# Loading 156 weight pieces as 78 transfers of 2 MB instead of 156 of 1 MB, with rows of 16 KB

## The chip, the cores and the metric

The kernel runs on all 8 cores of one Trainium2 chip. Every core runs the same program on its own share of the rows, and reads its own copy of the weights. The metric is the device time of the slowest core in microseconds.

## The reference, cut to what matters

One step of a decoder layer: a token-mixing sub-layer and a gated MLP, each between two RMSNorms. The rows are few (256 prompt positions and 8 sequences of 8 positions), the weights are large, in float32: `w_in` 2048 x 4352, `w_out` 2048 x 2048, `ffn_up` 2048 x 11264, `ffn_down` 5632 x 2048.

```python
def conv_ffn(x, prev, up, cw, cb, down):
    a = x @ up
    gate, val = jnp.split(a, 2, axis=-1)
    gc, new = causal_conv(gate, prev, cw)
    h = jax.nn.gelu(gc + cb, approximate=True) * val
    return h @ down, new

def block(x, ...):
    h = rmsnorm(x, g_mix_pre)
    p = h @ w_in
    ...
    mix = jnp.concatenate([ya, yb, yc], axis=-1) @ w_out
    x = x + rmsnorm(mix, g_mix_post)
    f, new_ffn = conv_ffn(rmsnorm(x, g_ffn_pre), ffn_prev, ffn_up, ffn_conv_w, ffn_conv_b, ffn_down)
    x = x + rmsnorm(f, g_ffn_post)
```

## The kernel before

The weights are cut into 182 pieces of 128 x 2048 float32 (1 MB): 0 to 33 are `w_in`, 34 to 49 `w_out`, 50 to 137 `w_up` (11 chunks of 4 gate and 4 value pieces), 138 to 181 `w_down`. Each core streams all of them once, in this order, since its few rows are the stationary operand of every matmul.

A piece passes through four engines. SP issues its load into one of `RAW` = 8 slots of `raw` (`load`, L310 and L311), after a wait until DVE has finished the piece that held the slot (`lo_done`). ACT copies it to `w_hi` in fp32r (L619, 8 slots) once its slot's semaphore `landed` says that all 16 DMA engines have delivered. DVE subtracts, `w_lo` = `raw` - `w_hi` (L856, 3 slots), and raises `lo_done`, which frees the raw slot. PE multiplies with both halves (L358 and L359) and raises `piece_used`, which frees the other two. Each engine takes its instructions in the order in which they are written: ACT's and DVE's other work (gate and value rows, convolution, GELU, the halves of h) stands between certain pieces of that sequence.

In HBM the 128 rows of 8 KB of a piece are stored in another order than the partitions: row j*32 + g belongs to partition 4*g + j (`GROUP` = 4), so that neighbouring partitions read 256 KB apart. The last five pieces (`FINE` = 177 and up) are loaded in column parts of 4 KB and 2 KB per row, to shorten the tail.

```python
def load(p):
    if p >= RAW:
        sp.wait_ge(lo_done, p - RAW + 1)
    sp.dma_start(raw[:, p % RAW, :],
                 interleaved(p)).then_inc(landed[p % RAW], 16)
```

Between the out projection (last piece 49) and the up projection there is a seam: x must be normed and turned (PE L513) before piece 50 can be used.

Of the kernel before, what the change touches and what calls it, by code (L numbers as in the profile page):

```python
# [28 lines left out]
P = 128  # L29
# [30 lines left out]
PIECE = KQ * C  # L60
# [12 lines left out]
P_OUT = IN_CHUNKS * KQ + 2  # L73
P_UP = P_OUT + ND * KQ
P_DOWN = P_UP + 2 * NU * KQ
PIECES = P_DOWN + ND * NU
# [5 lines left out]
HC = C // 2  # L82
NB = ND + 1
RAW, HI, LO = 8, 4, 3
GROUP = 4


V_PRE, V_FFN, V_NORM = 0, KD, 2 * KD
# [16 lines left out]
def build():  # L105
    nc = bass.Bass("TRN2", target_bir_lowering=False)

    def given(name, shape):
        return nc.dram_tensor(name, shape, F32, kind="ExternalInput").ap()
# [1 line left out]
    def result(name, shape):  # L111
        return nc.dram_tensor(name, shape, F32, kind="ExternalOutput").ap()

    w_in = given("w_in", [P_OUT, P, PIECE])
    w_out = given("w_out", [P_UP - P_OUT, P, PIECE])
    w_up = given("w_up", [P_DOWN - P_UP, P, PIECE])
    w_down = given("w_down", [PIECES - P_DOWN, P, PIECE])
    x_t = given("x_t", [P, KD * NM])
    xx_t = given("xx_t", [P, KD * NX])
    vecs_d = given("vecs", [P, V_ALL])  # L120
# [17 lines left out]
    def weights(p):  # L138
        for src, first in ((w_down, P_DOWN), (w_up, P_UP), (w_out, P_OUT), (w_in, 0)):
            if p >= first:  # L140
                return src[p - first]

    def interleaved(p):

        return weights(p).rearrange("(j g) c -> g j c", j=GROUP)


    at = {}
# [16 lines left out]
    def sb(name, shape, where=None, plus=0, dt=F32):  # L165
        return nc.alloc_sbuf_tensor_at(name, shape, dt, offset=at[where or name] + 32 * -(-plus // 8))

    raw = sb("raw", [P, RAW, PIECE])
# [57 lines left out]
    with ExitStack() as ctx:  # L226
        def sem(name):
            return ctx.enter_context(nc.semaphore(name))
# [4 lines left out]
        landed = [sem(f"landed{i}") for i in range(RAW)]  # L233
        part_landed = [sem(f"part_landed{i}") for i in range(len(PARTS))]
        hi_done, lo_done, piece_used = sem("hi_done"), sem("lo_done"), sem("piece_used")
# [43 lines left out]
        def part_cols(part):  # L279

            a, n = PARTS[part]
            return slice(a * C, (a + n) * C)
# [22 lines left out]
        @block.sync  # L305
        def _(sp):
            def load(p):

                if p >= RAW:
                    sp.wait_ge(lo_done, p - RAW + 1)  # L310
                sp.dma_start(raw[:, p % RAW, :],  # L311
                             interleaved(p)).then_inc(landed[p % RAW], 16)

            sp.dma_start(xt[:, :, :].rearrange("p k t -> p (k t)"), x_t).then_inc(xt_in, 16)
            sp.dma_start(vecs[:, :], vecs_d).then_inc(vecs_in, 16)
            for p in range(2):
                load(p)
            sp.dma_start(xxt[:, :, :].rearrange("p k t -> p (k t)"), xx_t).then_inc(xxt_in, 16)
            load(2)
            sp.dma_start(consts[0:NX, 0:K_Z], consts_d[0:NX, 0:K_Z]).then_inc(consts_in, 16)  # L320
            sp.dma_start(consts[0:SR, K_Z:K_ALL], consts_d[0:SR, K_Z:K_ALL]).then_inc(consts_in, 16)
            for p in range(3, 9):
                load(p)

            sp.wait_ge(x_summed, 1)
            sp.dma_start(p_sb[NM:NM + PH, X0:X0 + POOL_W], pool_hist).then_inc(pool_hist_in, 16)
            sp.dma_start(ws[0:LOW, 0, :, :].rearrange("p h q -> p (h q)"), ws_d[0:LOW, :]).then_inc(ws_in, 16)
            sp.dma_start(ws[0:NX, 1, :, :].rearrange("p h q -> p (h q)"), ws_d[LOW:LOW + NX, :]).then_inc(ws_in, 16)
            sp.dma_start(bias_row[:, :], bias_d).then_inc(bias_in, 16)
            sp.dma_start(norm_rows[32:MR, :], sgu_norm.to_broadcast([MR - 32, SGU_W])).then_inc(norm_in, 16)  # L330
            for p in range(9, 20):
                load(p)

            sp.wait_ge(early_lo, 2)
            sp.dma_start(z_sb[NM:NM + CH, :], conv_hist).then_inc(conv_hist_in, 16)
            for p in range(20, FINE):
                load(p)
            for p in range(FINE, PIECES):
                sp.wait_ge(lo_done, p - RAW + 1)
                for part in PARTS_OF[p - FINE]:  # L340
                    o = part_cols(part)
                    sp.dma_start(raw[:, p % RAW, o],
                                 interleaved(p)[:, :, o]).then_inc(part_landed[part], 16)
            for n in range(ND):
                sp.wait_ge(y_done, n + 1)
                sp.dma_start(y_out[:, n * C:(n + 1) * C], f_sum[:, n * C:(n + 1) * C]).then_inc(y_stored, 16)
            sp.wait_ge(y_stored, 16 * ND)
            sp.wait_ge(stored, 16 * 3)
            sp.wait_ge(xa_stored, 16 * 3)
# [261 lines left out]
        def _(act):  # L611
            def split(first, last):

                for p in range(first, last + 1):
                    act.wait_ge(landed[p % RAW], 16 * (p // RAW + 1))

                    if p >= HI:
                        act.wait_ge(piece_used, p - HI + 1)
                    act.activation(w_hi[:, p % HI, :], raw[:, p % RAW, :], ACT.Copy).then_inc(hi_done, 1)  # L619
# [18 lines left out]
            act.wait_ge(gained, 1)  # L638
            act.activation(a1[:, :, 0:NM], xg[:, :, :], ACT.Copy).then_inc(early_hi, 1)
            split(0, 1)  # L640
            root(M_X, 1, SM, 1)
            act.wait_ge(xxt_in, 16)
            act.activation(sq_x[:, :, :], xxt[:, :, :], ACT.Square).then_inc(x_squared, 1)
            split(2, 2)
            act.wait_ge(gained, 2)
            act.activation(ax_hi[:, :, :], xxt[:, :, :], ACT.Copy).then_inc(early_hi, 1)
# [26 lines left out]
            for n in range(ND):  # L673
                split(n + 3, n + 3)
                x_rows(n)
# [711 lines left out]
```

## Time and profile before

| | |
|---|---|
| median of the runs | 592.18 us |
| the profiled execution's own time | 593.28 us |
| its span (slowest core, 3) | 591.7 us; the eight cores 589.2 to 591.7 us |
| PE, DVE, ACT busy | 460.6, 486.8, 403.2 us |
| moved by DMA | 193.87 MB, mean 328 GB/s over the span |
| weights' queue (q1), share of 16 engines | 96.5% |
| mean granted TensorE clock, dies | 0.926 and 0.932 |

A busy time is the union of an engine's instructions. The share of a DMA queue is the time that its packets took, over 16 engines times the span; a packet that waits for memory counts as busy. Times on the timeline are from the span's start.

### The profile page before, as it was taken

What the parts mean: (1) busy time and instruction counts of PE and PEld (TensorE: products, weight loads), DVE (VectorE), ACT (ScalarE), POOL (GpSimd) and SP (SyncE); (2) the same over time, 40 slices, a digit from 0 to 9 for tenths busy, and PEclk for the clock granted to TensorE, in tenths of its full rate; (3) what the DMA queues carried; (4) which work ended last, traced back from release to release, by engine and by line L of the source; (5) the groups of instructions that cost most, each with busy time, mean ns of one, the idle gap of its engine ahead of it and who ended that gap; (6) DMA issues with size and microseconds to landing.
All of it is one profiled execution on the core that took longest, in us unless ns stands there. A gap on an engine that the chain in (4) does not pass through costs nothing.

```text
span 591.7 us, 6739 instructions; the slowest of 8 cores (589.2 to 591.7 us)
## 1 busy us (share of the span) xinstructions
PE 460.6 (78%) x2012; PEld 331.8 (56%) x2012; DVE 486.8 (82%) x465; ACT 403.2 (68%) x320; POOL 12.2 (2%) x28
## 2 busy tenths in 40 slices
PE   4799989888774977979779787697776886666774
PEld 4577857665443655656546555465554544444573
DVE  2766798999789999898898978889788877787886
ACT  4765785867786778667676676666766776666673
POOL 2020000100000000000000000000000000000000
PEclk9989987989995989779788898988989999999998
DMA  8999999999999999999999999999999999999991
GB/s 241 332 332 331 345 339 342 341 329 342 332 348 341 344 339 337 326 351 337 346 341 329 340 347 339 342 343 333 343 344 337 339 339 336 326 346 344 337 283 40
DMA packets 28999, 193.87 MB, mean 328 GB/s; under 512 B 3576, under 2 KB 3849, under 8 KB 6308
## 3 DMA queue, kind: packets, MB, share of 16 engines
q1 hardware_dynamic: 28660, 193.24, 96.5%
q8 instruction: 17, 0.28, 0.2%
q0 software_dynamic: 304, 0.21, 0.1%
q14 instruction: 18, 0.15, 0.1%
HBM read 192.85 MB, written 0.58 MB: 327 GB/s over the span
## 4 chain that ended last, share of the span: by engine, by line
DMA 48%; DVE 17%; PE 14%; issue 11%; ACT 8%; DVEq 1%; SPq 0%; ACTq 0%
DMA raw<-w_down 20%; DMA raw<-w_up 20%; DVE w_lo L856 12%; ACT w_hi L619 6%; DMA raw<-w_in 5%; PE acc L358 5%; PE acc L359 4%; DMA raw<-w_out 3%; DVE gate_y L1110 1%; PE acc L393 1%; PE acc L395 1%; PE acc L394 1%; DVE gate_y L1108 1%; PE tp L358 1%; DVE x L1055 0%
## 5 line engine op out<-in xcount | busy, mean ns | idle before, releaser
L856 DVE TENSOR_TENSOR w_lo<-raw,w_hi 128x2048 fp32r<-128x2048 f32 x177 | 401.0, 2289 | 78.8 <-ACT w_hi L619 50.9
L619 ACT ACTIVATE w_hi<-raw 128x2048 fp32r<-128x2048 f32 x177 | 335.5, 1911 | 118.0 <-DMA raw<-w_up 41.5
L358 PE MATMUL acc<-w_hi,mix 128*112 128x512 f32 x416 | 182.4, 439 | 58.3 <-DVE w_lo L856 57.4
L359 PE MATMUL acc<-w_lo,mix 128*112 128x512 f32 x416 | 175.9, 423 | 0.0
L358 PEld LDWEIGHTS acc<-w_hi,mix 128*112 128x112 f32 x416 | 79.9, 192 | 104.4 <-issue 81.7
L359 PEld LDWEIGHTS acc<-w_lo,mix 128*112 128x112 f32 x416 | 80.3, 193 | 22.8
L358 PE MATMUL acc<-w_hi,h_st 128*112 128x512 f32 (+1 forms) x176 | 65.2, 380 | 35.4 <-DVE w_lo L856 34.6
L358 PE MATMUL acc<-w_hi,a 128*122 128x512 f32 (+1 forms) x144 | 61.3, 428 | 10.3 <-DVE w_lo L856 10.3
L359 PE MATMUL acc<-w_lo,h_st 128*112 128x512 f32 (+1 forms) x176 | 62.5, 365 | 0.0
L358 PEld LDWEIGHTS acc<-w_hi,h_st 128*112 128x112 f32 x176 | 30.7, 174 | 56.1 <-issue 50.2
L359 PE MATMUL acc<-w_lo,a 128*122 128x512 f32 (+1 forms) x144 | 59.7, 417 | 0.0
L358 PEld LDWEIGHTS acc<-w_hi,a 128*122 128x122 f32 x144 | 29.9, 208 | 19.9 <-issue 13.8
L359 PEld LDWEIGHTS acc<-w_lo,h_st 128*112 128x112 f32 x176 | 30.8, 175 | 5.6
L359 PEld LDWEIGHTS acc<-w_lo,a 128*122 128x122 f32 x144 | 30.0, 209 | 5.4
L773 ACT ACTIVATE gate_sb<-acc,small 112x512 f32<-112x512 f32 x11 | 7.6, 689 | 28.4 <-PE acc L359 26.3
L1110 DVE SCALAR_TENSOR_TENSOR gate_y<-tp,vecs_sb,gate_y 128x43 f32<-128x43 f32 x88 | 17.0, 256 | 2.3
L365 PE MATMUL tp<-ones,sq_m 128*122 128x1 f32 x32 | 6.7, 345 | 8.8 <-ACT sq_m L637 8.8
L865 DVE TENSOR_TENSOR w_lo<-raw,w_hi 128x512 fp32r<-128x512 f32 (+1 forms) x14 | 12.1, 915 | 1.1 <-ACT w_hi L632 1.0
L632 ACT ACTIVATE w_hi<-raw 128x512 fp32r<-128x512 f32 (+1 forms) x14 | 10.8, 808 | 3.1 <-DMA raw<-w_down 3.1
L358 PE MATMUL tp<-w_hi,h_st 128*112 128x256 f32 x44 | 11.7, 298 | 1.2 <-DVE w_lo L865 1.2
L548 PEld LDWEIGHTS tp<-consts_sb,val_sb 112*128 112x128 f32 x88 | 11.5, 191 | 1.1
L539 PEld LDWEIGHTS tp<-consts_sb,gate_sb 112*128 112x128 f32 x88 | 11.5, 191 | 1.1
(146 smaller groups left out, 284.6 us busy)
## 6 DMA issues: line engine op xcount, KB each, us to landing
raw<-w_up SPq DMA_DIRECT2D x88, 1024.0 KB, 18.7
raw<-w_down SPq DMA_DIRECT2D x39, 1024.0 KB, 20.2
raw<-w_in SPq DMA_DIRECT2D x34, 1024.0 KB, 15.3
raw<-w_out SPq DMA_DIRECT2D x16, 1024.0 KB, 17.1
raw<-w_down SPq DMA_DIRECT2D x6, 512.0 KB, 19.7
raw<-w_down SPq DMA_DIRECT2D x8, 256.0 KB, 15.0
xxt<-xx_t SPq DMA_DIRECT2D x1, 640.0 KB, 13.3
xt<-x_t SPq DMA_DIRECT2D x1, 464.0 KB, 4.4
```

The source lines that it names most:

```text
L358: pe.matmul(bank, lhs, hi, start=first, stop=False)
L359: return pe.matmul(bank, lhs, lo, start=False, stop=last)
L365: ins = pe.matmul(tp[0][0:SM, 0:1], sq_m[:, k, :], ones[:, 0:1], start=k == 0, stop=k == KD - 1)
L393: pe.matmul(bank, ax_hi[:, k, :], hi, start=first, stop=False)
L539: ins = pe.matmul(tp[c % 2][:, j * NZ:(j + 1) * NZ], gate_sb[0:SR, c % 2, j * P:(j + 1) * P], consts[0:SR, K_Z:K_Z + NZ], start=True, stop ...
L548: ins = pe.matmul(tp[2 + c % 2][:, j * NR:(j + 1) * NR], val_sb[0:SR, c % 2, j * P:(j + 1) * P], consts[0:SR, K_SUM:K_SUM + NR], start=Tru ...
L619: act.activation(w_hi[:, p % HI, :], raw[:, p % RAW, :], ACT.Copy).then_inc(hi_done, 1)
L632: act.activation(w_hi[:, p % HI, o], raw[:, p % RAW, o], ACT.Copy).then_inc(hi_done, 1)
L773: act.activation(gate_sb[0:SR, c % 2, :], acc[up_bank(c, 0)][0:SR, :], ACT.Copy, scale=small[0:SR, S_R2:S_R2 + 1]).then_inc(gate_out, 1)
L856: dve.tensor_tensor(w_lo[:, p % LO, :], raw[:, p % RAW, :], w_hi[:, p % HI, :].bitcast(F32), ALU.subtract).then_inc(lo_done, 1)
L865: dve.tensor_tensor(w_lo[:, p % LO, o], raw[:, p % RAW, o], w_hi[:, p % HI, o].bitcast(F32), ALU.subtract).then_inc(lo_done, 1)
L1110: ins = dve.scalar_tensor_tensor(out=y, in0=zi, scalar=wi, in1=y, op0=ALU.mult, op1=ALU.add)
```

## The change

Pieces 20 to 175 are loaded in pairs: one transfer of 2 MB fills two neighbouring slots, 16 KB per partition. The pair waits until both of its slots are free, and both pieces' landing is told by the semaphore of the even slot. In HBM a pair's 128 rows of 16 KB are stored so that row j*16 + g belongs to partition 8*g + j (`PAIR_GROUP` = 8). Pieces 0 to 19 and 176 to 181 are loaded as before. The order of the work on PE, DVE, ACT and GpSimd is the same, and so is what they compute.

```diff
-GROUP = 4
+GROUP, PAIR_GROUP = 4, 8
+PAIRED, UNPAIRED = 20, (PIECES - 5) // 2 * 2
...
-    w_in = given("w_in", [P_OUT, P, PIECE])
+    w_in = given("w_in", [P_OUT // 2, 2 * P * PIECE])
...
-        return weights(p).rearrange("(j g) c -> g j c", j=GROUP)
+        return weights(p).rearrange("(h j g c) -> h g j c", h=2, j=GROUP, c=PIECE)[p % 2]
+
+    def interleaved_pair(p):
+
+        return weights(p).rearrange("(j g c) -> g j c", j=PAIR_GROUP, c=2 * PIECE)
+
+    def paired(p):
+        return PAIRED <= p < UNPAIRED
...
             def load(p):
 
+                if paired(p):
+                    if p % 2 == 0:
+                        sp.wait_ge(lo_done, p + 1 - RAW + 1)
+                        sp.dma_start(raw[:, p % RAW:p % RAW + 2, :].rearrange("p s c -> p (s c)"),
+                                     interleaved_pair(p)).then_inc(landed[p % RAW], 16)
+                    return
                 if p >= RAW:
                     sp.wait_ge(lo_done, p - RAW + 1)
...
             def split(first, last):
 
                 for p in range(first, last + 1):
-                    act.wait_ge(landed[p % RAW], 16 * (p // RAW + 1))
+                    first_of = p - p % 2 if paired(p) else p
+                    act.wait_ge(landed[first_of % RAW], 16 * (first_of // RAW + 1))
```

The other lines of the diff store the weights in that order on the host.

SP's queue from piece 9 to the first fine part, before (a row is a line of the program, an operation with its tiles and shape, the semaphores it waits for, and how many in a row):

```order
L311 DMA raw<-w_in 128x1x2048 [waits lo_done] x11
L335 DMA z_sb<-conv_hist 2x768 [waits early_lo]
L311 DMA raw<-w_in 128x1x2048 [waits lo_done] x14
L311 DMA raw<-w_out 128x1x2048 [waits lo_done] x16
L311 DMA raw<-w_up 128x1x2048 [waits lo_done] x88
L311 DMA raw<-w_down 128x1x2048 [waits lo_done] x39
L342 DMA raw<-w_down 128x1x1024 [waits lo_done]
```

The same place of SP's queue in the changed kernel:

```order
L325 DMA raw<-w_in 128x1x2048 [waits lo_done] x11
L349 DMA z_sb<-conv_hist 2x768 [waits early_lo]
L320 DMA raw<-w_in 128x1x4096 [waits lo_done] x7
L320 DMA raw<-w_out 128x1x4096 [waits lo_done] x8
L320 DMA raw<-w_up 128x1x4096 [waits lo_done] x44
L320 DMA raw<-w_down 128x1x4096 [waits lo_done] x19
L325 DMA raw<-w_down 128x1x2048 [waits lo_done]
L356 DMA raw<-w_down 128x1x1024 [waits lo_done]
```

156 loads have become 78 of twice the width, and the last single one (piece 176) stands alone.

ACT's queue in the second chunk of the up projection, before (landed0 to landed7 are the slots' semaphores):

```order
L619 ACTIVATE w_hi<-raw 128x2048 [waits landed7,piece_used]
L773 ACTIVATE gate_sb<-acc,small 112x512 [waits piece_used]
L619 ACTIVATE w_hi<-raw 128x2048 [waits landed0,piece_used]
L619 ACTIVATE w_hi<-raw 128x2048 [waits landed1,piece_used]
L792 ACTIVATE h_st<-hf_sb 128x4x43 [waits hf_done]
L619 ACTIVATE w_hi<-raw 128x2048 [waits landed2,piece_used]
L619 ACTIVATE w_hi<-raw 128x2048 [waits landed3,piece_used]
L780 ACTIVATE val_sb<-acc,small 112x512 [waits piece_used]
```

And in the changed kernel:

```order
L634 ACTIVATE w_hi<-raw 128x2048 [waits landed6,piece_used]
L788 ACTIVATE gate_sb<-acc,small 112x512 [waits piece_used]
L634 ACTIVATE w_hi<-raw 128x2048 [waits landed0,piece_used] x2
L807 ACTIVATE h_st<-hf_sb 128x4x43 [waits hf_done]
L634 ACTIVATE w_hi<-raw 128x2048 [waits landed2,piece_used] x2
L795 ACTIVATE val_sb<-acc,small 112x512 [waits piece_used]
```

No instruction has changed its place; a copy now waits for the even slot's semaphore, which both pieces of a pair share.

## Rows read from the trace of the kernel before

**Rows 1.** The profile's page, the span in 40 slices: DMA share in tenths, GB/s.
```profile
DMA  8999999999999999999999999999999999999991
GB/s 241 332 332 331 345 339 342 341 329 342 332 348 341 344 339 337 326 351 337 346 341 329 340 347 339 342 343 333 343 344 337 339 339 336 326 346 344 337 283 40
```

**Rows 2.** Busy time by stretch, from the windows view; columns in its first row.
```profile
core 3: us, PE busy (x) PEld busy (x) DVE busy (x) ACT busy (x) POOL busy (x), PEclk, DMA share, GB/s
30.00:130.00 100.00, 93.22 (x446) 71.86 (x445) 81.26 (x62) 68.31 (x51) 6.54 (x9) 0.92 1.00 338
130.00:230.00 100.00, 77.57 (x319) 52.09 (x319) 89.01 (x89) 75.96 (x72) 1.67 (x3) 0.91 1.00 340
230.00:330.00 100.00, 82.78 (x337) 59.80 (x337) 87.88 (x105) 68.62 (x51) 0.00 (x0) 0.86 1.00 339
330.00:430.00 100.00, 76.72 (x319) 54.98 (x318) 84.89 (x94) 67.45 (x48) 0.00 (x0) 0.91 1.00 341
430.00:530.00 100.00, 72.53 (x289) 46.76 (x287) 81.13 (x65) 69.05 (x50) 0.58 (x1) 0.98 1.00 338
...
560.00:567.00 7.00, 4.77 (x39) 4.40 (x38) 5.26 (x4) 4.87 (x4) 0.00 (x0) 1.00 0.99 310
...
577.00:592.00 15.00, 6.08 (x40) 5.03 (x40) 9.70 (x22) 4.78 (x11) 0.00 (x0) 0.85 0.13 39
```

**Rows 3.** DMA view, 130 to 520 us; queue rows: packets, MB, share of 16 engines.
```profile
DMA packets 18226, 132.35 MB, mean 339 GB/s; under 512 B 2045, under 2 KB 2077, under 8 KB 2093
...
q1 hardware_dynamic: 18124, 131.99, 99.5%
```

**Rows 4.** Waits of SP: us in total, times, longest.
```profile
SPq L310 <- DVE w_lo L856: 430.5, 168, 9.4
```

**Rows 5.** DMA view, whole span, issues: line, count, KB each, median us to landing.
```profile
raw<-w_up SPq DMA_DIRECT2D x88, 1024.0 KB, 18.7
...
y<-f_sum SPq DMA_DIRECT2D x4, 96.0 KB, 1.9
```

**Rows 6.** DMA view, 562 to 567 us, where rows are 4 KB.
```profile
DMA packets 394, 1.47 MB, mean 294 GB/s; under 512 B 41, under 2 KB 41, under 8 KB 388
...
q1 hardware_dynamic: 393, 1.45, 97.5%
```

**Rows 7.** DMA view, 572 to 576 us, where rows are 2 KB.
```profile
DMA packets 615, 1.13 MB, mean 282 GB/s; under 512 B 74, under 2 KB 74, under 8 KB 615
...
q1 hardware_dynamic: 615, 1.13, 82.3%
```

**Rows 8.** Groups of instructions, 130 to 520 us; busy us, mean ns, idle before.
```profile
L856 DVE TENSOR_TENSOR w_lo<-raw,w_hi 128x2048 fp32r<-128x2048 f32 x126 | 285.0, 2289 | 45.5 <-ACT w_hi L619 32.2 <-PE acc L359 13.1
L619 ACT ACTIVATE w_hi<-raw 128x2048 fp32r<-128x2048 f32 x126 | 238.8, 1910 | 76.8 <-DMA raw<-w_up 41.5 <-DMA raw<-w_down 19.7 <-DMA raw<-w_out 9.6
```

**Rows 9.** Stretch 68 to 100 us, landings of L311; then ACT's group, 68 to 125 us.
```profile
L311 SPq DMA_DIRECT2D raw<-w_in x10: 534/535/545, 70.1 to 99.8; - x10
...
DMA to landing us min/median/max: 12.4/13.5/15.0
...
L619 ACT ACTIVATE w_hi<-raw 128x2048 fp32r<-128x2048 f32 x20 | 37.4, 1908 | 9.2 <-PE acc L359 7.7 <-DMA raw<-w_out 1.4
```

**Rows 10.** Seam of mix and up: timeline of PE and SP, landings of L311.
```profile
184.62 1.95 PE L513 MATMUL tp<-consts_sb,x 43*128 43x43 f32 x12 [8.64 <-DVE x L1055]
...
190.60 0.53 SPq L311 DMA_DIRECT2D raw<-w_up  x1
...
194.47 0.54 SPq L311 DMA_DIRECT2D raw<-w_up  x1
...
L311 SPq DMA_DIRECT2D raw<-w_up x2: 534/534/535, 190.6 to 194.5; - x2
...
DMA to landing us min/median/max: 11.1/11.5/12.0
```

**Rows 11.** DVE's timeline at the end: start us, us, line, idle before.
```profile
566.46 2.29 DVE L856 TENSOR_TENSOR w_lo<-raw,w_hi 128x2048 fp32r<-128x2048 f32 x1 [0.46 <-ACT w_hi L619]
568.67 2.35 DVE L865 TENSOR_TENSOR w_lo<-raw,w_hi 128x1024 fp32r<-128x1024 f32 x2
571.43 2.44 DVE L865 TENSOR_TENSOR w_lo<-raw,w_hi 128x1024 fp32r<-128x1024 f32 x2 [0.40 <-ACT w_hi L632]
...
575.95 1.23 DVE L865 TENSOR_TENSOR w_lo<-raw,w_hi 128x1024 fp32r<-128x1024 f32 x1 [0.63 <-ACT w_hi L632]
...
577.85 4.91 DVE L865 TENSOR_TENSOR w_lo<-raw,w_hi 128x512 fp32r<-128x512 f32 x8
```

More of the change, by code:

```diff
@@ L112, in result @@
         return nc.dram_tensor(name, shape, F32, kind="ExternalOutput").ap()
-    w_in = given("w_in", [P_OUT, P, PIECE])
-    w_out = given("w_out", [P_UP - P_OUT, P, PIECE])
-    w_up = given("w_up", [P_DOWN - P_UP, P, PIECE])
-    w_down = given("w_down", [PIECES - P_DOWN, P, PIECE])
+    w_in = given("w_in", [P_OUT // 2, 2 * P * PIECE])
+    w_out = given("w_out", [(P_UP - P_OUT) // 2, 2 * P * PIECE])
+    w_up = given("w_up", [(P_DOWN - P_UP) // 2, 2 * P * PIECE])
+    w_down = given("w_down", [(PIECES - P_DOWN) // 2, 2 * P * PIECE])
     x_t = given("x_t", [P, KD * NM])
@@ L140, in weights @@
             if p >= first:
-                return src[p - first]
+                return src[(p - first) // 2]
     def interleaved(p):
-        return weights(p).rearrange("(j g) c -> g j c", j=GROUP)
+        return weights(p).rearrange("(h j g c) -> h g j c", h=2, j=GROUP, c=PIECE)[p % 2]
[3 more added lines that the diff above has]
+        return PAIRED <= p < UNPAIRED
     at = {}
@@ L1323, with apart @@
                               narrow.transpose(0, 2, 1, 3).reshape(NU, P, PIECE)])
-    def apart(w):
-        return np.ascontiguousarray(w.reshape(-1, P // GROUP, GROUP, PIECE).transpose(0, 2, 1, 3).reshape(-1, P, PIECE))
-    shared = {"w_in": apart(win_p), "w_out": apart(wout_p), "w_up": apart(wup_p), "w_down": apart(wdown_p),
+    def apart(w, first):
+        out = np.empty((len(w) // 2, 2 * P * PIECE), np.float32)
+        for i in range(len(out)):
+            if PAIRED <= first + 2 * i < UNPAIRED:
+                rows = w[2 * i:2 * i + 2].transpose(1, 0, 2).reshape(P // PAIR_GROUP, PAIR_GROUP, 2 * PIECE)
+                out[i] = rows.transpose(1, 0, 2).reshape(-1)
+            else:
+                rows = w[2 * i:2 * i + 2].reshape(2, P // GROUP, GROUP, PIECE)
+                out[i] = rows.transpose(0, 2, 1, 3).reshape(-1)
+        return out
+    shared = {"w_in": apart(win_p, 0), "w_out": apart(wout_p, P_OUT), "w_up": apart(wup_p, P_UP),
+              "w_down": apart(wdown_p, P_DOWN),
               "g_mix_post": np.ascontiguousarray(g_mix_post), "g_ffn_post": np.ascontiguousarray(g_ffn_post),
```

## The prediction

> **What bounds the kernel now.** I read the page from the bottleneck outwards. The 40 slices say it at once [rows 1]: from the second slice to the last but two the digits of DMA stand at 9 and the bytes per second between 326 and 351 GB/s, whatever stage the kernel is in. The busy times by stage sharpen this [rows 2]: in each of five stretches of 100 us, through w_in, w_out, w_up and w_down, the DMA share is 1.00 and the rate 338 to 341 GB/s, while PE's busy time moves from 73 to 93 us, DVE's from 81 to 89 us and ACT's from 67 to 76 us. So the rate doesn't follow the compute engines. The DMA view of the stretch 130 to 520 us [rows 3] puts the weights' own queue at 99.5% of 16 engines: no engine ever lacks a descriptor there. SP, which issues the loads, waits 430.5 us for freed slots [rows 4], and a transfer lands a median of 18.7 us after its issue in w_up [rows 5], though 1 MB at 339 GB/s takes only 1.05 MB / 339 = 3.1 us: five other pieces are queued ahead of each. The kernel is a stream of weights, with a ramp ahead of it and some 15 us of compute behind it (577 to 592 us, DMA share 0.13), and its time is bytes over rate. Whatever the change does to SP's instructions (535 ns each [rows 9], hidden behind those waits), only two things reach the end: the rate of the stream, or a stretch in which the queue runs dry.
>
> **The change part by part.** 78 pairs (pieces 20 to 175, 156 pieces, 156 x 1.0486 = 163.6 MB) go as 2 MB transfers. At the 339 GB/s of rows 3 this part of the stream takes 482.5 us.
>
> *Packets.* Rows 3 hold 18124 packets on the weights' queue, of which about 2045 are under 512 B (the semaphore records, 16 per transfer); the other 16079 are rows of 8 KB. 390 us x 16 engines x 99.5% = 6209 engine-us, or 0.386 us per row. The change makes half as many rows, each of 16 KB, and what it saves is the part of a packet's time that doesn't grow with its size, f. The trace before has no saturated 16 KB row, so I bound f with smaller packets. Between 562 and 567 us the last pieces go in rows of 4 KB [rows 6]: 80 engine-us x 97.5% / 352 = 0.222 us each, so f = 2 x 0.222 - 0.386 = 0.057 us. Between 572 and 576 us rows of 2 KB go at 82.3% [rows 7]: 64 x 82.3% / 541 = 0.0974 us, and four of them, 0.389 us, cost as much as one of 8 KB: f = 0.003 / 3 = 0.001 us. The first figure is too high (those 4 KB are half rows, so the addresses change too), the second too low (the queue is no longer full). Each engine has 8 rows fewer per pair, 78 x 8 = 624 in all: between 0.6 and 36 us saved. The ends are far apart, so I take their geometric mean, f = 0.0079 us: **-4.9 us**. I stay near the low end because the rate is so even in rows 2: a stream that is limited by what lies behind the engines gives nothing back for a shorter packet.
>
> A rule would promise far more: the Trainium skill's DMA: Bandwidth & Descriptors (section Bandwidth) gives 1 MB transfers 341 GB/s and 16 MB 425 GB/s, and fits a fixed 2.0 us per transfer. By that fit the sum would be 78 x 2.0 = 156 us shorter, an estimate from that page. The trace disagrees: with six transfers in flight and 99.5% busy, that fixed part already lies under other transfers.
>
> *The ring.* Eight slots held eight loads in flight or in work; now they hold four. SP issues a pair when the second of its slots is free: one period of 3.1 us later for its first piece. And both pieces land together, so ACT's 1.91 us and DVE's 2.29 us [rows 8] run as 1.91 + 2 x 2.29 = 6.5 us behind the landing where they took 4.2 us for a single piece: the second slot comes free 2.3 us later. What cover is there? In w_up 18.7 - 3.1 = 15.6 us of queue stand ahead of an issued piece; 15.6 - 3.1 - 2.3 = 10.2 us are left. The slimmest regular stretch is 68 to 100 us, where landings take 12.4 us at least [rows 9]: 12.4 - 5.4 - 3.1 = 3.9 us are left, and the first byte leaves at most 1.9 us after an issue (a whole store of 96 KB lands in that [rows 5]). So the queue doesn't run dry there, and the change costs nothing. The one exception is the seam between mix and up: PE waits 8.6 us for x, SP has its longest wait, 9.4 us, and two loads issued there land after 11.1 and 12.0 us [rows 4, 10]. The first goes out at 190.6 us and would now wait for the second, 3.9 us later (194.5 us), and for the 2.3 us that the last out-projection pair is split later: 6.2 of its 12.0 - 3.1 = 8.9 us of queue are gone, and 2.7 us are left against 1.9 us. I take **+1.0 us**, between nothing and 4, for engines that run ahead of the slowest.
>
> *Behind ACT's wait.* ACT takes its work in order, so a wait for a pair's first piece holds up to 3.1 us longer what stands behind it: the gate and value rows, the GELU, the high half of h. PE's turning and DVE's convolution wait for those. But their result is read only a chunk later, or in the down projection, and DVE and ACT still have gaps of 45.5 and 76.8 us in 130 to 520 us [rows 8]. Nothing; without that cover 2.3 us in each of 11 chunks, 25 us, which would show as a dry queue (E below is its slimmest place).
>
> *The tail.* Piece 176 and the five fine ones stay as they are, but 174 now lands with 175, so DVE leaves 176 some 1.7 us later (two subtractions behind one landing). DVE's gaps between there and the last subtractions, 0.40 + 0.63 us [rows 11], take back 1.0: **+0.7 us**.
>
> Sum: -4.9 + 1.0 + 0.7 = -3.2 us. The profiled execution took 593.3 us (its span is 591.7 us, 1.6 us lie around it), so 590.1 us on that footing; the median of the runs is 592.2 us, 1.1 us under the profiled one, hence **589.0 us**.
>
> **The rivals.**
> *B, the rate doesn't move at all.* For it: rows 2. Then only ring and tail count: 592.2 + 1.7 = 593.9 us.
> *C, long rows lift the rate to the best slice,* 351 GB/s [rows 1]: 163.6 MB take 466.1 us, 16.4 less; with 1.7 us of cost, 577.5 us. For it: the 4 KB rows of rows 6, where halving the rows took the rate from 339 to 310 GB/s [rows 2]; doubling might give part of that again. Against it: the extra fall may be one of addresses.
> *D, the new addresses collide.* Eight partitions in turn, each 256 KB from the next, now span 2 MB where four spanned 1 MB; if engines that run side by side meet in the same part of the memory, each packet stretches. Rows 6 and 2 show that an address pattern can cost 9% (310 against 339). At the worst slice of the page, 326 GB/s, the pairs take 501.8 us, 19.3 more: 592.2 + 19.3 + 1.7 = 613.2 us. It decides from 332 GB/s down: 482.5 x (339 / 332 - 1) = 10.2 us, with the 1.7 us of cost 2%. Against it: the distance of neighbours and the 16 rows that make up 256 KB are kept. The Trainium skill speaks for it: DMA: Bandwidth & Descriptors (Latency and other measured facts) reports copies whose rows lie a large power of two apart at 207 GB/s for 512 KiB and 164 GB/s for 2 MiB. No run here shows that.
> *E, the ring starves in w_in.* Between 68 and 125 us 3.9 - 1.9 = 2.0 us of cover are left. If the pairs make compute 4.2 us later there than I reckon, each of the 7 w_in pairs waits 2.2 us: 589.0 + 15.4 = 604.4 us. Against it: of the 9.2 us that ACT idles there, 7.7 are for PE and 1.4 for landings [rows 9], so a later landing is mostly not the last wait.
>
> **How the numbers follow.** My forecast 0.48 (its own range 585 to 592.5), B 0.22, C 0.17, D 0.09, E 0.04. About 2% is what a measurement of this kernel can tell from no change, that is under 580.3 us or over 604.0 us: C is faster, D and E slower, the rest the same: 0.17, 0.70, 0.13. The range reaches down to 576 us, past C's middle, and up to 600 us, which leaves out D, E and a little of C: under 2 in 10.
>
> **What would show it.** Packets on the weights' queue down by some 10000 rows and 1250 records; rate of the paired stretch 342 to 344 GB/s at 99% busy: right. 338 to 341: B. Near 350: C. Under 333 at 99% busy: D. A share under 97% somewhere between 68 and 125 us, or after 195 us: the ring. Wrong altogether if a 16 KB row is cut into smaller packets: then the packet count stays, and only ring and addresses act.

## The result, and the profile after

The changed kernel takes 848.44 us (median of 11 runs, 837.71 to 860.29) beside 592.17 us before: a ratio of 1.432, 95% interval 1.425 to 1.439. That is far outside the predicted range.

The page of the changed kernel, the rows that answer to [rows 1] and the queue's rows (40 slices of 21 us each):

```profile
span 849.9 us, 6583 instructions; the slowest of 8 cores (766.1 to 849.9 us)
...
DMA  8999999999999999999999999999999999999992
GB/s 273 336 344 254 217 221 221 218 221 216 218 217 221 221 222 221 220 223 223 225 226 224 221 221 221 222 222 223 221 223 221 226 222 223 224 223 223 224 295 88
DMA packets 17766, 193.86 MB, mean 228 GB/s; under 512 B 2328, under 2 KB 2601, under 8 KB 5060
...
q1 hardware_dynamic: 17428, 193.24, 98.3%
```

The DMA digits still stand at 9 throughout, but from the fifth slice on, as soon as the pairs begin, the rate is 216 to 226 GB/s where it was 326 to 351. The packets have fallen as they should, to 17428 on this queue, so a 16 KB row is one packet. The same row of the page before:

```profile
q1 hardware_dynamic: 28660, 193.24, 96.5%
```

Busy times by stretch, as in [rows 2] (times, busy us and count per engine, clock, DMA share, GB/s):

```profile
core 5: us, PE busy (x) PEld busy (x) DVE busy (x) ACT busy (x) POOL busy (x), PEclk, DMA share, GB/s
20.00:60.00 40.00, 37.94 (x207) 28.91 (x206) 27.39 (x19) 27.53 (x22) 3.02 (x5) 1.00 1.00 341
80.00:180.00 100.00, 68.66 (x237) 50.94 (x237) 57.49 (x42) 42.35 (x27) 3.23 (x6) 0.76 1.01 219
380.00:480.00 100.00, 68.05 (x220) 49.35 (x218) 54.66 (x68) 43.54 (x32) 0.00 (x0) 0.74 1.01 224
680.00:780.00 100.00, 63.93 (x180) 41.84 (x180) 50.59 (x27) 43.04 (x33) 0.00 (x0) 0.78 1.01 223
```

341 GB/s while single pieces are loaded, 219 to 224 with pairs, at a DMA share of 1.01: the engines always have a packet in hand, and each packet takes longer. The DMA view of the paired stretch, as in [rows 3]:

```profile
DMA packets 9219, 133.15 MB, mean 222 GB/s; under 512 B 1045, under 2 KB 1077, under 8 KB 1093
...
q1 hardware_dynamic: 9118, 132.80, 100.7%
```

600 us x 16 x 100.7% = 9667 engine-us over 9118 - 1045 = 8073 rows of 16 KB: 1.197 us for a row, where two rows of 8 KB took 0.772 us. Nearly the whole loss lies there: 163.6 MB at 222 GB/s take 737 us instead of 482.5, 254 us more; the spans differ by 849.9 - 591.7 = 258 us. The groups of DVE and ACT, as in [rows 8]:

```profile
L871 DVE TENSOR_TENSOR w_lo<-raw,w_hi 128x2048 fp32r<-128x2048 f32 x126 | 283.9, 2288 | 259.2 <-ACT w_hi L634 259.2
L634 ACT ACTIVATE w_hi<-raw 128x2048 fp32r<-128x2048 f32 x126 | 235.6, 1903 | 321.3 <-DMA raw<-w_up 216.7 <-DMA raw<-w_down 73.2 <-DMA raw<-w_out 25.8
```

Each copy and subtraction takes what it took; ACT now idles 321 us for landings, and DVE 259 us behind ACT. The eight cores of this one execution end between 766 and 850 us, each on its own. The two fast runs took 842.69 and 848.44 us and this profiled one, a slow run, 851.5 us, so the loss is there in either state. Core 7, the fastest, starts in the same way as core 5 and creeps up:

```profile
GB/s 257 337 344 311 229 225 224 225 228 225 228 225 228 228 231 228 234 235 242 242 251 247 254 260 272 283 278 256 251 278 293 280 287 292 280 277 265 251 304 37
```

From 225 GB/s to 250 and then 290 without any change in what is loaded. So a cause is wanted that can loosen by itself.

### The profile page after: what moved, and what is told of

Read it like the earlier page. It is cut to its first block, busy times and chain, and to the rows that moved or that the text cites. A ratio compares the mean times of both kernels' runs of the same rounds, so it can differ in the third digit from the quotient of the medians.

```text
span 849.9 us, 6583 instructions; the slowest of 8 cores (766.1 to 849.9 us)
## 1 busy us (share of the span) xinstructions
PE 564.9 (66%) x2012; PEld 409.9 (48%) x2012; DVE 485.5 (57%) x465; ACT 398.0 (47%) x320; POOL 10.7 (1%) x28
## 2 busy tenths in 40 slices
DMA packets 17766, 193.86 MB, mean 228 GB/s; under 512 B 2328, under 2 KB 2601, under 8 KB 5060
## 3 DMA queue, kind: packets, MB, share of 16 engines
q1 hardware_dynamic: 17428, 193.24, 98.3%
## 4 chain that ended last, share of the span: by engine, by line
DMA 70%; DVE 11%; PE 8%; ACT 6%; issue 4%; SPq 0%; DVEq 0%; ACTq 0%
DMA raw<-w_up 36%; DMA raw<-w_down 18%; DVE w_lo L871 9%; DMA raw<-w_in 9%; DMA raw<-w_out 7%; ACT w_hi L634 5%; PE acc L372 2%; PE acc L373 2%; PE tp L372 1%; PE acc L409 1%; PE acc L407 1%; PE acc L408 1%; PE tp L373 1%; PE acc L511 0%; ACT junk L774 0%
## 5 line engine op out<-in xcount | busy, mean ns | idle before, releaser
L372 PE MATMUL acc<-w_hi,mix 128*112 128x512 f32 x416 | 224.4, 539 | 162.0 <-DVE w_lo L871 161.8
L373 PE MATMUL acc<-w_lo,mix 128*112 128x512 f32 x416 | 215.9, 519 | 0.0
L372 PEld LDWEIGHTS acc<-w_hi,mix 128*112 128x112 f32 x416 | 103.9, 250 | 214.8 <-issue 179.8
L372 PE MATMUL acc<-w_hi,h_st 128*112 128x512 f32 (+1 forms) x176 | 83.5, 481 | 68.8 <-DVE w_lo L871 68.6
L373 PEld LDWEIGHTS acc<-w_lo,mix 128*112 128x112 f32 x416 | 104.1, 250 | 34.1
L372 PEld LDWEIGHTS acc<-w_hi,h_st 128*112 128x112 f32 x176 | 41.9, 238 | 89.1 <-issue 78.4
L373 PE MATMUL acc<-w_lo,h_st 128*112 128x512 f32 (+1 forms) x176 | 80.7, 465 | 0.0
L373 PEld LDWEIGHTS acc<-w_lo,h_st 128*112 128x112 f32 x176 | 42.1, 239 | 10.6
L1123 DVE TENSOR_SCALAR gate_y<-tp,vecs_sb 128x43 f32<-128x43 f32 x44 | 11.0, 315 | 0.0
L553 PE MATMUL tp<-consts_sb,gate_sb 112*128 112x45 f32 x88 | 10.8, 275 | 0.0
```

Source lines behind the costliest of these rows:

```text
L372: pe.matmul(bank, lhs, hi, start=first, stop=False)
L373: return pe.matmul(bank, lhs, lo, start=False, stop=last)
L553: ins = pe.matmul(tp[c % 2][:, j * NZ:(j + 1) * NZ], gate_sb[0:SR, c % 2, j * P:(j + 1) * P], consts[0:SR, K_Z:K_Z + NZ], start=True, stop ...
L1123: ins = dve.tensor_scalar(y, zi, wi, vec(V_FBIAS + KQ * c + j, 1), ALU.mult, ALU.add)
```

## The experiments

Three theories were held against each other. *Port*: with 16 groups of 8 partitions each DMA engine gets 8 neighbouring partitions, and two engines write through one port of the on-chip memory at the same time while other ports stand idle. *Row*: a 16 KB row is slow in itself. *Address*: the rows' distance in the off-chip memory makes them collide (rival D). The comparisons ran on three other chips, where the kernel before takes 600.1 to 600.7 us; the ratios count.

**One number of the changed kernel put back.**

```diff
-GROUP, PAIR_GROUP = 4, 8
+GROUP, PAIR_GROUP = 4, 4
```

> The changed kernel with one number put back: the rows of a pair are laid out in 4 groups of 32 (PAIR_GROUP = 4), so that the source pattern's outer dimension is 32 as before the change; transfers of 2 MB and rows of 16 KB stay, neighbouring partitions now read 512 KB apart. Port theory (an outer dimension of 16 hands each DMA engine 8 neighbouring partitions, so that two engines write through one port of the on-chip memory at a time, half the ports stand idle and a 16 KB row takes 2 x 0.61 us): rate back at 338 to 345 GB/s, 585 to 596 us. Row theory (a row of 16 KB is slow in itself): stays at 220 to 250 GB/s, 820 to 860 us. Address theory (rows whose distance is a large power of two collide in the off-chip memory): no better than the changed kernel, since 512 KB is a larger power of two, 820 us or more.

Measured: 600.22 us, ratio 0.9993 (0.9976 to 1.0011). A second measurement of the same kernel, beside the ring alone (below):

> The same kernel as pair16k_32x4 once more, beside the ring alone and in more rounds: its difference to the ring alone is what 16 KB rows and 2 MB transfers are worth by themselves. The prediction's packet term says -4.9 us (0 to -36) against the ring alone, that is about -3 us against the kernel before. Row theory in its weak form (long rows help little or nothing): within 1 us of the ring alone.

Measured: 599.50 us, ratio 0.9991 (0.9977 to 1.0006). Its page:

```profile
DMA  8999999999999899999999999999999999999991
GB/s 235 326 335 332 333 342 338 334 334 336 341 338 338 274 317 344 330 343 325 337 327 336 334 340 329 340 330 344 342 340 339 341 335 334 344 341 335 328 292 63
DMA packets 17766, 193.86 MB, mean 324 GB/s; under 512 B 2328, under 2 KB 2601, under 8 KB 5060
```

The same 17766 packets as in the changed kernel, the same 16 KB rows and 2 MB transfers, and the rate between ramp and tail is back at 317 to 344 GB/s but for one slice (the 14th, with the seam of mix and up, below). The row theory falls; the address theory in its plain form too, since neighbours now read 512 KB apart.

**The other way round: the kernel before with groups of 8.**

```diff
-GROUP = 4
+GROUP = 8
```

> The kernel before with one number changed: GROUP = 8 instead of 4, so 1 MB transfers and rows of 8 KB as before, but an outer dimension of 16 with 8 neighbouring partitions each, 128 KB apart. Port theory: rate falls to 220 to 260 GB/s in all stages, 800 to 880 us. Row theory: no change, 590 to 595 us. Address theory: at most some per cent, since 128 KB is a smaller power of two than 256 KB.

Measured: 776.12 us (3 runs, 760.17 to 803.64) beside 600.72 us. Its page:

```profile
DMA  8999999999999999999999999999999999999992
GB/s 213 230 225 237 232 233 234 238 240 241 241 243 245 249 244 238 238 235 235 232 234 235 238 248 251 261 261 272 318 321 306 318 305 297 307 331 328 344 249 78
```

Rows of 8 KB and transfers of 1 MB are slowed by the grouping alone, to some 240 GB/s. In the last third the rate climbs above 300 by itself, with the same pattern. On the other cores of this execution it rises at other times, and on core 4 it falls again: 360 to 370 GB/s in slices 11 to 13, 226 in slices 15 and 16. So the pattern of addresses alone doesn't fix the rate; that it is how the engines stand to each other is so far only argued. The climb is also why the expected 800 to 880 us was too much.

**Padding.** The changed kernel with 4 KB behind every 256 KB, so that neighbouring partitions read 260 KB apart (the 16 rows of 16 KB inside each 256 KB stay as they are):

```diff
-    w_in = given("w_in", [P_OUT // 2, 2 * P * PIECE])
+    w_in = given("w_in", [P_OUT // 2, 2 * P * PIECE + PAIR_GROUP * PAD])
...
-        return weights(p).rearrange("(j g c) -> g j c", j=PAIR_GROUP, c=2 * PIECE)
+        rows = weights(p).rearrange("(j r) -> j r", j=PAIR_GROUP)[:, 0:P // PAIR_GROUP * 2 * PIECE]
+        return rows.rearrange("j (g c) -> g j c", c=2 * PIECE)
...
```

> The changed kernel with 4 KB of padding behind every 256 KB in the off-chip memory, so that neighbouring partitions read 260 KB apart instead of 256; nothing else is changed. Port theory and row theory: no change, 830 to 860 us and 220 to 250 GB/s. Address theory: rate restored, 585 to 600 us.

Measured: 850.8 us (2 runs), beside 848.44 us without it. Windows of 20 to 60, 80 to 180 and 180 to 780 us:

```profile
20.00:60.00 40.00, 37.17 (x200) 28.08 (x199) 27.15 (x19) 27.07 (x22) 3.01 (x5) 0.96 0.99 332
80.00:180.00 100.00, 68.08 (x238) 50.22 (x237) 57.64 (x42) 43.02 (x27) 3.22 (x6) 0.77 1.01 218
180.00:780.00 600.00, 383.67 (x1230) 268.18 (x1228) 333.84 (x342) 272.07 (x215) 1.07 (x2) 0.78 1.01 224
```

The address theory has lost the one thing that it promised.

**Streams of their own.** The kernel before, then eight patterns one after the other with nothing else running (first and last partition, floats of a row, groups, partitions of a group, floats from partition to partition in a group):

```diff
...
+            streams = (
+                (0, P, PIECE, 32, 4, 32 * PIECE),
+                (0, P, PIECE, 16, 8, 16 * PIECE),
+                (0, P, 2 * PIECE, 32, 4, 64 * PIECE),
+                (0, P, 2 * PIECE, 16, 8, 32 * PIECE),
+                (0, P, 2 * PIECE, 16, 8, 33 * PIECE),
+                (0, 64, 2 * PIECE, 16, 4, 32 * PIECE),
+                (32, 96, 2 * PIECE, 16, 4, 32 * PIECE),
+                (64, P, 2 * PIECE, 16, 4, 32 * PIECE),
+            )
+            k = 0
+            for first, last, c, groups, j, pitch in streams:
+                size = (last - first) * c // MB
+                for i in range(24 // size):
+                    if k >= 4:
+                        sp.wait_ge(ring[k % 4], 16 * (k // 4))
+                    sp.dma_start(tile(k, first, last)[:, 0:c],
+                                 rows(i * size, groups, j, c, pitch)).then_inc(ring[k % 4], 16)
+                    k += 1
...
```

> The kernel before, and behind its last store eight further streams of 24 MB each, loaded from w_up into the raw slots and used by nobody, four transfers in flight, one pattern after the other: (1) rows of 8 KB, 32 groups of 4 partitions; (2) 8 KB, 16 groups of 8; (3) 16 KB, 32 groups of 4; (4) 16 KB, 16 groups of 8, 256 KB apart; (5) the same, 264 KB apart; (6) 16 KB, 16 groups of 4 partitions into partitions 0 to 63; (7) the same source into partitions 32 to 95; (8) the same into 64 to 127. Only the rate of each stream in the trace counts. Port theory: (1) and (3) at 330 to 350 GB/s, (2), (4) and (5) at 215 to 280; (6) and (8) near 218, half of what 16 ports take, and (7) back above 320, since partitions 32 to 95 lie on all 16 ports while 0 to 63 and 64 to 127 lie on 8. Row theory: (3) to (8) slow, (1) and (2) fast. Address theory: (4) slow and (5) fast, and (6), (7) and (8) alike.

A window inside each stream, in that order (last two columns: DMA share, GB/s):

```profile
core 5: us, PE busy (x) PEld busy (x) DVE busy (x) ACT busy (x) POOL busy (x), PEclk, DMA share, GB/s
602.00:676.00 74.00, 0.00 (x0) 0.00 (x0) 0.00 (x0) 0.00 (x0) 0.00 (x0) 0.50 0.99 323
684.00:792.00 108.00, 0.00 (x0) 0.00 (x0) 0.00 (x0) 0.00 (x0) 0.00 (x0) 0.50 1.02 224
800.00:870.00 70.00, 0.00 (x0) 0.00 (x0) 0.00 (x0) 0.00 (x0) 0.00 (x0) 0.50 0.99 342
878.00:990.00 112.00, 0.00 (x0) 0.00 (x0) 0.00 (x0) 0.00 (x0) 0.00 (x0) 0.50 1.01 214
998.00:1107.00 109.00, 0.00 (x0) 0.00 (x0) 0.00 (x0) 0.00 (x0) 0.00 (x0) 0.50 1.01 220
1115.00:1232.00 117.00, 0.00 (x0) 0.00 (x0) 0.00 (x0) 0.00 (x0) 0.00 (x0) 0.50 1.01 206
1241.00:1313.00 72.00, 0.00 (x0) 0.00 (x0) 0.00 (x0) 0.00 (x0) 0.00 (x0) 0.50 0.98 330
1322.00:1438.00 116.00, 0.00 (x0) 0.00 (x0) 0.00 (x0) 0.00 (x0) 0.00 (x0) 0.50 1.01 205
```

Streams 1 and 3, with 32 groups, run at 323 and 342 GB/s, streams 2, 4 and 5, with 16 groups of 8, at 224, 214 and 220, whether rows are 8 or 16 KB and whether they lie 128, 256 or 264 KB apart. The last three settle on which side it is. They read the very same addresses with the very same rows and 16 groups of 4; only the partitions that they are written to differ. Into 0 to 63: 206 GB/s. Into 32 to 95: 330. Into 64 to 127: 205. So in these three streams the limit is where the rows are written, not where they are read. The Trainium skill's SBUF — State Buffer (section "Door 1: The DMA port swizzle") says that DMA reaches 16 ports, that partition p and p + 32 of one half lie on the same port, and that 0 to 63 therefore reach only 8 of them, as do 64 to 127, while 32 to 95 reach all 16 by its table. The trace agrees: half the ports, 206 GB/s.

In the changed kernel all 16 ports are written, but if an engine takes one group of 8 partitions, it writes four rows through one port and four through the next, and the engine four groups on does the same at the same time: by that table 8 ports work and 8 stand idle. This allotment of groups to engines is inferred, since the trace doesn't name a packet's engine, and no run here shows it directly. It would explain why the rate of full collision (214 to 224 GB/s) is nearly that of half the ports (205), and why it can loosen.

**Engines set apart.** If it is a matter of step, engines that start half a transfer apart should not collide. `stagger` is (12, 4) in stream (4) and (4,) in stream (5), the number of groups of 4 partitions in each short transfer that goes ahead; which engines these occupy is inferred as well.

```diff
...
+                todo = [(4 * n, n, 4, c, 4 * n * c) for n in stagger]
+                todo += [(last, groups, j, c, pitch)] * (48 // size)
...
```

> The kernel before, and behind its last store further streams of 48 MB each that nobody uses, four transfers in flight: (1) rows of 8 KB, 32 groups of 4; (2) 16 KB, 32 groups of 4; (3) 16 KB, 16 groups of 8, as in the changed kernel; (4) the same, but ahead of it one transfer that occupies engines 0 to 11 for four rows and one that occupies engines 0 to 3 for four more, so that engines which share two ports start half a transfer apart; (5) the same with the second of these alone, so that only engines 0 to 3 against 4 to 7 are apart; (6) 8 KB, partition p reads row p (plain order); (7) the same with 16 KB; (8) 8 KB, 64 groups of 2. Port theory with the engines in step: (3) 205 to 225 GB/s at first, (4) 300 to 345 from its start, (5) not much over (3) in the long run, since the slowest engines gate the ring, but with a DMA share well under 1; (1), (2), (6), (7) and (8) at 300 to 345, as each engine then writes one port of its own. If the rate depends on the off-chip addresses instead, (3), (4) and (5) are alike, and (6) and (7), with neighbours 8 and 16 KB apart, differ from (1) and (2).

The eight streams on the slowest core:

```profile
608.00:750.00 142.00, 0.00 (x0) 0.00 (x0) 0.00 (x0) 0.00 (x0) 0.00 (x0) 0.50 0.99 339
762.00:900.00 138.00, 0.00 (x0) 0.00 (x0) 0.00 (x0) 0.00 (x0) 0.00 (x0) 0.50 1.00 346
912.00:1140.00 228.00, 0.00 (x0) 0.00 (x0) 0.00 (x0) 0.00 (x0) 0.00 (x0) 0.50 1.01 212
1153.00:1350.00 197.00, 0.00 (x0) 0.00 (x0) 0.00 (x0) 0.00 (x0) 0.00 (x0) 0.50 1.00 249
1365.00:1580.00 215.00, 0.00 (x0) 0.00 (x0) 0.00 (x0) 0.00 (x0) 0.00 (x0) 0.50 1.01 221
1598.00:1735.00 137.00, 0.00 (x0) 0.00 (x0) 0.00 (x0) 0.00 (x0) 0.00 (x0) 0.50 1.00 343
1750.00:1885.00 135.00, 0.00 (x0) 0.00 (x0) 0.00 (x0) 0.00 (x0) 0.00 (x0) 0.50 1.00 341
1900.00:2030.00 130.00, 0.00 (x0) 0.00 (x0) 0.00 (x0) 0.00 (x0) 0.00 (x0) 0.50 0.99 356
```

And the staggered stream (4) on two other cores:

```profile
core 0: us, PE busy (x) PEld busy (x) DVE busy (x) ACT busy (x) POOL busy (x), PEclk, DMA share, GB/s
1160.00:1280.00 120.00, 0.00 (x0) 0.00 (x0) 0.00 (x0) 0.00 (x0) 0.00 (x0) 0.50 1.00 247
...
core 1: us, PE busy (x) PEld busy (x) DVE busy (x) ACT busy (x) POOL busy (x), PEclk, DMA share, GB/s
1160.00:1280.00 120.00, 0.00 (x0) 0.00 (x0) 0.00 (x0) 0.00 (x0) 0.00 (x0) 0.50 1.00 292
```

Without the stagger, stream (3) stays at 212 GB/s; with it, from the start, 249 here and 247 and 292 there: the same rows, distances and destination run faster because of what the engines did before. It is not the 300 that I expected, so the stagger speaks for engines in step without showing that this is all of it. Stream (5), set apart in one half only, stays at 221 here, but its share is 1.01 and not well under 1: there I was wrong, and whether the ring of four transfers brings the engines back into step is open. Streams (6) and (7), in plain order, 8 and 16 KB from their neighbours, run at 343 and 341, and (8), 64 groups of 2, at 356. Into 128 partitions, 32, 64 and 128 groups are all fine, and 16 groups of 8 are not. The number 16 alone is not to blame: 16 groups of 4 ran at 330 GB/s into partitions 32 to 95.

In the whole kernel with 64 groups of 2:

```diff
-GROUP = 4
+GROUP = 2
```

> The kernel before with GROUP = 2 instead of 4: 64 groups of 2 partitions, 512 KB apart, transfers and rows as before. Port theory: 64 is split over the engines like 32 and 128, one port for each engine, so within 1% of the kernel before; if instead any other grouping than 32 by 4 hurts, 760 us or more as with 16 by 8.

Measured: 602.05 us, ratio 1.0035 (1.0021 to 1.0049). No collision; a third of a per cent is all that the other grouping and 512 KB instead of 256 KB between neighbours cost together.

**What the ring costs.** The kernel before, with the pairs' gating alone:

```diff
-                    sp.wait_ge(lo_done, p - RAW + 1)
+                    both = PAIRED <= p < UNPAIRED and p % 2 == 0
+                    sp.wait_ge(lo_done, p + both - RAW + 1)
...
                     act.wait_ge(landed[p % RAW], 16 * (p // RAW + 1))
+                    if PAIRED <= p < UNPAIRED and p % 2 == 0:
+                        act.wait_ge(landed[(p + 1) % RAW], 16 * (p // RAW + 1))
```

> The kernel before, with the pairs' gating alone: transfers of 1 MB and rows of 8 KB in 4 groups of 32 as before, but for pieces 20 to 175 SP issues both loads of a pair only when both slots are free, and ACT copies the first piece only when both have landed. The prediction's ring and tail terms say +1.7 us (0 to 4). If the coarser ring runs dry, the DMA share falls under 97% between 68 and 125 us or after 195 us and the time rises by 10 us or more. If ring and tail cost nothing, within 1 us of the kernel before.

Measured: 604.84 us, ratio 1.0077 (1.0058 to 1.0097), 4.5 us over the kernel before (600.36). Its windows of 68 to 130, 180 to 210 and 210 to 560 us, and the DMA view of 195 to 210 us:

```profile
68.00:130.00 62.00, 53.48 (x224) 40.01 (x223) 53.66 (x44) 42.44 (x30) 2.07 (x4) 0.90 1.00 332
180.00:210.00 30.00, 19.82 (x82) 13.49 (x80) 27.73 (x40) 23.37 (x33) 0.49 (x1) 0.83 0.91 297
210.00:560.00 350.00, 267.51 (x1077) 186.83 (x1078) 288.82 (x293) 231.53 (x167) 0.58 (x1) 0.93 1.00 335
```

```profile
DMA  8999987997859422211009689999599449949599
GB/s 285 328 328 371 306 284 306 371 415 284 240 197 328 175 87 87 87 44 44 22 0 240 153 328 415 393 393 393 218 328 262 131 153 306 284 197 350 197 371 415
...
q1 hardware_dynamic: 511, 3.76, 80.1%
```

The share is 1.00 in w_in and after 210 us, and 0.91 at the seam; from about 200 us the digits fall to 2 and less, and at 202.5 us the queue is dry, on the place that the prediction named. 30 us x (341 - 297) / 341 = 3.9 us are lost there, an estimate against the 341 GB/s that the kernel before moved between 180 and 210 us, on the first chip:

```profile
180.00:210.00 30.00, 23.90 (x102) 17.40 (x103) 27.80 (x43) 23.46 (x28) 0.49 (x1) 0.81 0.99 341
```

**A version without that.** 32 groups, and pieces 46 to 65 single:

```diff
...
+SEAM = range(46, 66)
...
-        return PAIRED <= p < UNPAIRED
+        return PAIRED <= p < UNPAIRED and p not in SEAM
...
```

> Pairs with rows of 16 KB in 4 groups of 32 as in pair16k_32x4, except that pieces 46 to 65, around the seam of mix and up, are loaded singly as before the change. If the ring's price is paid at the seam alone (DMA share 0.91 to 0.94 between 180 and 210 us, some 3.9 us), it comes back and the 16 KB rows' gain stays: 4 to 5 us under the kernel before, ratio 0.991 to 0.994, with a share of 0.99 there. If the price is spread over all pairs, the time stays as in pair16k_32x4, ratio 0.999.

Measured: 598.53 us beside 600.14, ratio 0.9972 (0.9954 to 0.9990). The windows of 180 to 210 and 210 to 560 us:

```profile
180.00:210.00 30.00, 20.16 (x81) 14.30 (x79) 27.89 (x40) 23.06 (x32) 0.49 (x1) 0.77 0.99 331
210.00:560.00 350.00, 274.40 (x1088) 191.16 (x1088) 290.79 (x293) 233.96 (x169) 0.58 (x1) 0.91 1.00 336
```

The seam runs at a share of 0.99 again, so the dry spell is gone; the time fell by 1.6 us and not by 4 to 5. Where the rest stays is open. It is the fastest version of this study, by little: its interval overlaps that of the pairs with 32 groups (0.9977 to 1.0006).

> The same as seam_single, but the pairs' rows stand in plain order in the off-chip memory: partition p reads row p, 16 KB from its neighbour. Port theory: the plain pattern also gives each engine a port of its own, and the distance of neighbours means nothing: within 0.3% of seam_single. Address theory: some per cent slower, since neighbours are no longer 512 KB apart.

Measured: 604.90 us, ratio 1.0072 (1.0044 to 1.0100), 1% over seam_single, where within 0.3% was expected. Plain order, 128 groups of one partition, doesn't collide either, but it costs a per cent. It changes the grouping (32 to 128) and the distance of neighbours (512 to 16 KB) at once, and which of the two costs it the run can't tell: a small remainder of the address theory may be true.

## Why the prediction was wrong, point by point

*What bounds the kernel*: right. Bytes over rate, before and after, and the rate is nearly the whole loss (254 of 258 us).

*Packets, -4.9 us*: the step that failed. It priced a 16 KB row as two 8 KB rows less a fixed part f, counted "8 rows fewer per pair" for each engine, and put the new grouping of the partitions at nothing without a reason on the writing side. The change also made the source pattern's outer dimension 16 instead of 32, which the diff shows in one argument, `j=PAIR_GROUP`. The 16 KB row cost 1.197 us, and not about 0.76, which is 254 us over the pairs; with 32 groups put back that loss is gone (ratio 0.9993). Pairs with 32 groups, without that regrouping, stand 5.3 us under the ring alone (599.50 and 604.84 us). That this meets 4.9 is in part luck: the term was the geometric mean of 0.6 and 36 us, and between 210 and 560 us the rate is 338 and 336 GB/s in the two runs of these pairs and 335 in the ring alone, not the 342 to 344 named as the sign of being right. Where in the trace the gain lies the runs don't tell, and rows, transfer size and the distance of neighbours changed together. The Trainium skill's fit set beside the term, a fixed 2.0 us per transfer, stands in DMA: Bandwidth & Descriptors, section Anatomy of one DMA — SWDGE (gpsimd) path, for transfers issued by GpSimd. The 156 us estimated from it are not borne out here: 78 transfers fewer came to 5.3 us.

*The ring, +1.0 us, and the tail, +0.7*: 4.5 us together, measured alone, where 1.7 were forecast. The place was right, the seam, with w_in and w_up untouched as reckoned; the size was at the upper end of "between nothing and 4", with 3.9 us at the seam. I had counted the slowest engine's cover; the DMA view shows most of the engines idle from about 200 us, and all of them at about 202.5 us.

*Behind ACT's wait, nothing*: no loss is seen in the up projection, whose share from 210 us on is 1.00 in ring_only.

*The sum*: -3.2 us for packets, ring and tail. With 32 groups the same three parts gave -0.9 us (599.50 beside 600.36 us, ratio between 0.9977 and 1.0006): not told from nothing.

*Rival D, addresses collide, 0.09*: right in sign, and the sign of its trace came (under 333 GB/s at a share of 99%). Its mechanism was wrong, so that the sign came was luck: padding brought nothing back, and the destination alone switched the rate. The Trainium skill's rule that I set beside it (DMA: Bandwidth & Descriptors, section Latency and other measured facts), on row pitches of large powers of two, isn't what acts here: 264 KB instead of 256 gave 220 against 214 GB/s in the streams, 512 KB with 32 groups ran at 342 GB/s. Its figures are for copies between two tensors in HBM, where it calls 214 GB/s full, so its 207 GB/s for 512 KiB is hardly a slow rate. Its price was wrong too. I bounded it by the worst slice of the page, 326 GB/s, but slices of a pattern that never collides are no bound for one that does. That "the 16 rows that make up 256 KB are kept", my argument against it, was true and beside the point.

*B, C and E*: the rate moved, downward; w_in doesn't starve.

One detail ahead of the prediction is wrong: `w_hi` has 4 slots, not 8. No number rests on it.

## What to carry to other kernels

When the grouping of partitions in a transfer's access pattern is changed, that is the first thing to price, ahead of sizes and distances, since by these runs it can decide whether the writing side is used in full (through which engine writes which partitions, as inferred above). Here 32, 64 and 128 groups ran at full rate and 16 groups of 8 at two thirds of it, with all engines shown as busy. Busy DMA engines with a lower rate call for a look at the time of one packet; two bare streams to different partitions tell the writing side from the reading side in one run.

## What the runs showed that was not expected

The collision can loosen by itself: cores of one execution ended 766 to 850 us after their start, and with 8 KB rows the rate rose from 240 to over 300 GB/s in the last third. And one of the two halves of the change, judged alone, is worth 5.3 us, the other costs 4.5: together they are nothing that can be told from the kernel before.
